# Entry of the Strassen stage of a streaming encoder layer: the order of ScalarE's work, the residual scaling moved to it, weight-ring slots by the order of reading, and a third weight block cast on ScalarE

## The chip, the cores and the metric

One core of a Trainium2 chip. The engines are called as the profile does: PE (TensorE) multiplies matrices, PEld is its weight load, ACT is ScalarE, DVE is VectorE, POOL is GpSimd, and SP only issues DMAs. The metric is the device time of one launch, in microseconds (us), lower is better.

## The reference

One layer for 1024 prompt frames and 32 sample frames. All work around the change lies in the channel sub-layer:

```python
h = x * (1 + sc2) + sh2
f, conv_new = conv_ffn(h, conv_buf, prm['w_up'], prm['b_up'], prm['conv_w'], prm['conv_b'], prm['w_down'])
x = layer_norm(ALPHA * x + g2 * f, prm['ln2_w'], prm['ln2_b'])
# conv_ffn: u = h @ w_up + b_up; causal depthwise conv of width 3 over positions,
#           split in (a, g); (a * gelu_tanh(g)) @ w_down
```

D_MODEL is 1024, the up projection has 5632 columns (44 panels of 128), the down projection has 2816 rows. Ahead of it lie the conditioning, the input projection, windowed attention, the mLSTM and the merge; the change leaves those alone.

## The kernel before, in words

**Numbers in pairs.** All large products are in fp32r with each operand split into a rounded high part and a low rest (high = value rounded, low = value minus high), and three products high*high, high*low, low*high. So each weight block needs two operations: a cast (the high part) and a subtraction (the low part).

**The feed-forward stage.** The 44 up panels form 22 pairs `pi` = 0 to 21, each with one a row (`r` = 0) and one g row (`r` = 1). Pairs 0 to 2 are computed as six plain panels (`SINGLES`, items "u"), called u0 to u5 here. From pair 3 (`PAIR0`) on a pair is one 2x2 Strassen product of seven terms with 512-column weight blocks A11, S1, S2, S3, A12, A22, S4 ("units"). A12 and A22 are plain blocks of the raw panels, like A11; the S blocks are sums that POOL adds first. Pairs 4 and 5, 6 and 7 and so on lie around the down projections "d" (two panels for each four up rows): the order is down 0, pairs 3 and 4, down 1, pairs 5 and 6, down 2, ... down 8, then pairs 19, 20 and 21 without a down projection between them, and then the last two down groups.

**PE** reads the terms of a pair in the order A11, S2, S1, S3, A12, A22, S4 (for pair 3: A11, S2, A12, S3, S1, A22, S4). Each term is two groups of 12 products of 264 columns. In front of the first group of a term PE waits for `w_ready`, the count of units that POOL has finished in its own order; other waits are for a PSUM bank to be free, for `fa_lo` (both halves of the activations that a down projection reads), for `s1_rd` (ACT has copied the A11 term out before A12 is added to the bank) and for `part_rd` and `ts_lo`.

**POOL** works strictly in the order of `PARTS` = A11, S1, S2, S3, A12, A22, S4. For A12 and A22 the cast is done by ACT (`plain_high`, counted in `a_hi`) and POOL only subtracts. `unit_free` waits until the slot of the ring of five (`w_unit`) has been read. The raw panels have two slots; both are given back to SP, which then loads the next, behind the sum for S4.

**ACT** has its program written out: `up_take` copies a plain panel's banks out, `up_tap` makes the conv's last tap, `ffn_gelu`, `ffn_round` (high part of the activations), `h2_full` and `sums_high` (the sums of the input that Strassen needs), `t1_high`; in the loop over pairs `first_take`, `plain_high`, `x_take`, which waits for the A12 term of the pair.

**DVE** has `sums_full`, `t2_low`, the two other conv taps (`ffn_conv`), `ffn_prod`, `ffn_low`, the `*_take` functions of the seven terms, `down_take` (adds a down result to the residual XC) and `residual_scale`, which multiplies the eight rows of XC by ALPHA before the first of them is added to.

There are eight PSUM banks, given out in rotation in the order of `FILLS`; the first group of u4 goes to the bank that held the first group of u2, and so waits for `up_take(2, 0)`.

## Time and profile before

| | |
|---|---|
| median of 3 runs | 1894.92 us (1891.34 to 1895.84) |
| profiled execution, its own time | 1895.71 us |
| span in its trace | 1893.9 us |
| mean granted clock of PE | 0.981 |
| busy | PE 1813.9 us, DVE 1130.8, POOL 862.4, ACT 608.7 |

The span runs from the first to the last instruction; about 1.8 us of the execution lie around it. PE is busy 96% of the span, so what counts are the few stretches in which it is idle and those in which it runs at the lower of its clock levels behind them. All times below are us from the start of the span.

### The profile page before, as it was taken

The page shows a single profiled execution, that of the slowest core. Times are in us where ns is not written, and L with a number is a line of the kernel's source. Part 1 is how long each engine was busy: PE and PEld are TensorE (multiplying, and loading weights), DVE is VectorE, ACT ScalarE, POOL GpSimd, SP SyncE. Part 2 cuts the span into 40 slices and gives each one's busy share as a digit, 9 for nine tenths or more (in the row PEclk, how much of TensorE's full clock was granted, in tenths as well). Part 3 has the DMA queues.
Part 4 walks back from the last instruction along what each step waited for, and adds up shares of the span by engine and source line. Part 5 has one row for each costly group of instructions (what it writes and reads, how often), then busy time and mean ns, then how long its engine had stood idle before and what let it go on. Part 6 is the DMA issues. An engine that isn't in the chain of part 4 may idle for free.

```text
span 1893.9 us, 30909 instructions
## 1 busy us (share of the span) xinstructions
PE 1813.9 (96%) x12255; PEld 1737.0 (92%) x12255; DVE 1130.8 (60%) x2002; ACT 608.7 (32%) x1375; POOL 862.4 (46%) x605
## 2 busy tenths in 40 slices
PE   7999999999999999999999996889999999999984
PEld 6999888888999999899999996889999999999983
DVE  4837875773322324364345869675676668666687
ACT  3213444433222323342111685122222222322345
POOL 0332212212222222133336357297778778877851
PEclk9999999999999999999999998899999999999997
DMA  9443321114334334265333001011111111101112
GB/s 389 167 145 107 120 85 69 57 57 136 97 107 125 123 107 121 84 230 182 125 125 102 12 12 49 23 46 45 45 46 68 39 53 45 68 23 68 45 34 83
DMA packets 78903, 173.44 MB, mean 92 GB/s; under 512 B 9300, under 2 KB 42452, under 8 KB 78632
## 3 DMA queue, kind: packets, MB, share of 16 engines
q1 hardware_dynamic: 55112, 119.63, 18.8%
q10 hardware_dynamic: 23648, 51.84, 7.7%
q8 instruction: 97, 1.59, 0.4%
q14 instruction: 46, 0.38, 0.1%
HBM read 139.21 MB, written 32.24 MB: 91 GB/s over the span
## 4 chain that ended last, share of the span: by engine, by line
PE 84%; DVE 6%; POOL 2%; ACT 2%; DMA 2%; DVEq 2%; issue 2%; ACTq 0%; SPq 0%; POOLq 0%
PE acc L607 37%; PE px L889 12%; PE acc L889 7%; PE px L935 6%; PE acc L935 4%; PE px L854 2%; PE px L678 1%; PE acc L854 1%; PE px L878 1%; PE px L707 1%; PE px L690 1%; PE px L704 1%; PE px L780 1%; PE px L779 1%; PE px L778 1%
## 5 line engine op out<-in xcount | busy, mean ns | idle before, releaser
L607 PE MATMUL acc<-x_hilo_a,w_hilo 128*128 128x352 f32 x4032 | 664.3, 324 | 2.6 <-ACT x_c L1037 1.7
L607 PEld LDWEIGHTS acc<-x_hilo_a,w_hilo 128*128 128x128 f32 x4032 | 643.1, 188 | 10.8 <-issue 10.0
L485 POOL CAST w_hilo<-w_raw 128x1024 fp32r<-128x1024 f32 x73 | 84.8, 1162 | 732.7 <-PE acc L607 624.8
L510 POOL TENSOR_TENSOR w_unit<-w_raw,w_unit 128x512 fp32r<-128x512 f32 x116 | 171.5, 1478 | 70.6 <-ACT w_unit L1371 61.7
L487 POOL TENSOR_TENSOR w_hilo<-w_raw,w_hilo 128x1024 fp32r<-128x1024 f32 x73 | 189.0, 2589 | 5.8
L935 PE MATMUL px<-ffn_act,w_unit 128*128 128x352 f32 x900 | 152.0, 324 | 0.6 <-issue 0.5
L935 PEld LDWEIGHTS px<-ffn_act,w_unit 128*128 128x128 f32 x900 | 145.6, 189 | 1.6 <-issue 1.4
L889 PE MATMUL px<-x_hilo_a,w_unit 128*128 128x264 f32 x1128 | 145.2, 284 | 0.2 <-POOL w_unit L510 0.2
L1774 DVE SCALAR_TENSOR_TENSOR c_state<-c_state,stage,px 128x257 f32<-128x257 f32 x36 | 17.4, 482 | 206.9 <-PE px L780 206.9
L889 PEld LDWEIGHTS px<-x_hilo_a,w_unit 128*128 128x128 f32 x1128 | 140.5, 188 | 0.3 <-issue 0.3
L889 PE MATMUL px<-h_sums,w_unit 128*128 128x264 f32 x828 | 109.2, 287 | 3.5 <-POOL w_unit L510 3.5
L889 PEld LDWEIGHTS px<-h_sums,w_unit 128*128 128x128 f32 x828 | 105.1, 191 | 3.7 <-issue 3.7
L935 PE MATMUL acc<-ffn_act,w_unit 128*128 128x352 f32 x540 | 96.2, 332 | 9.3 <-issue 7.2
L1094 ACT ACTIVATE stage<-acc 128x352 f32<-128x352 f32 x123 | 55.3, 455 | 152.4 <-PE acc L607 148.0
L935 PEld LDWEIGHTS acc<-ffn_act,w_unit 128*128 128x128 f32 x540 | 90.3, 195 | 11.1 <-issue 9.0
L889 PE MATMUL acc<-x_hilo_a,w_unit 128*128 128x264 f32 x696 | 92.6, 289 | 5.8 <-POOL w_unit L510 5.8
L1079 ACT ACTIVATE probs<-probs,neg_max 128x192 f32<-128x192 f32 (+3 forms) x136 | 58.8, 433 | 121.5 <-DVE exp_sink L1647 121.5
L2011 DVE SCALAR_TENSOR_TENSOR x_c<-px,mod,x_c 128x352 f32<-128x352 f32 (+1 forms) x201 | 88.0, 482 | 11.8 <-PE px L935 11.1
L889 PEld LDWEIGHTS acc<-x_hilo_a,w_unit 128*128 128x128 f32 x696 | 89.4, 193 | 5.9 <-ACT u_row_g L1364 5.9
L1597 DVE CUSTOM_DVE_ANT_0 stage<-adaT_ring,silu_bc 128x1024 f32<-128x1024 f32 x64 | 87.0, 1396 | 2.4 <-issue 1.9
L510 POOL TENSOR_TENSOR w_unit<-w_sum,w_unit 128x512 fp32r<-128x512 f32 x57 | 83.6, 1467 | 4.6
L508 POOL CAST w_unit<-w_raw 128x512 fp32r<-128x512 f32 x78 | 73.3, 940 | 26.0 <-issue 11.1
(319 smaller groups left out, 3037.4 us busy)
## 6 DMA issues: line engine op xcount, KB each, us to landing
w_raw<-in_w_panels SPq DMA_DIRECT2D x141, 512.0 KB, 3.3
z_spill<-stage ACTq DMA_DIRECT2D x41, 528.0 KB, 2.7
...
ada_ring<-in_w_ada SPq DMA_DIRECT2D x16, 512.0 KB, 13.3
...
```

Of the source, the lines that this page charges most:

```text
L485: nc.gpsimd.tensor_copy(to[:, 0, :], raw[:, s, :]).then_inc(w_hi, 1)
L487: nc.gpsimd.tensor_tensor(to[:, 1, :], raw[:, s, :], to[:, 0, :].bitcast(F32), ALU.subtract).then_inc(w_ready, 1)
L508: nc.gpsimd.tensor_copy(to[:, 0, :], src).then_inc(w_hi, 1)
L510: nc.gpsimd.tensor_tensor(to[:, 1, :], src, to[:, 0, :].bitcast(F32), ALU.subtract).then_inc(w_ready, 1)
L607: last = mm(acc[:, n, 0:NW], whl[:, slot, wi, k * P:(k + 1) * P], rhs[:, xi, k, n * NW:(n + 1) * NW], start=(k == 0 and j == 0), stop=(k = ...
L854: last = mm(to, w[:, wi, k * P:(k + 1) * P], XA[:, xi, k, n * NW:(n + 1) * NW], start=(k == 0 and j == 0), stop=(k == KT - 1 and j == 2))
L889: last = mm(to, w[:, wi, k * P:(k + 1) * P], x[:, xi, k, q * QN:(q + 1) * QN], start=(start and k == 0 and i == 0), stop=(k == KH - 1 and ...
L935: done = mm(to, w[:, wi, col:col + P], act[:, xi, k, n * NW:(n + 1) * NW], start=(first and k == 0 and q == 0), stop=(last and k == 1 and ...
L1079: A(pb[0:R, hh, j, 0:w], pb[0:R, hh, j, 0:w], ACT.Exp, bias=nmx[0:R, hh, j:j + 1], accum_out=rsum[0:R, hh, j:j + 1])
L1094: A(ST[:, slot, n * NW:(n + 1) * NW], acc[:, n, 0:NW], ACT.Copy).then_inc(acc_free[n], 1)
L1597: V.tensor_tensor_reduce(ST[:, 2 + s, 0:D], adaT[:, i, :], sbc[:, s, :], 1.0, 0.0, ALU.mult, ALU.add, ast[:, i, s:s + 1])
L2011: last = V.scalar_tensor_tensor(XC[:, m, a:b], src[:, a - n * NW:b - n * NW], mod[:, 5, m, s:s + 1], XC[:, m, a:b], ALU.mult, ALU.add)
```

## The change

It has four parts.

1. On ACT, at the entry of the Strassen stage, `up_take(2, n)` comes ahead of `h2_full(3)`, `sums_high(2)` and `sums_high(3)`, and `up_take(1, 2)` ahead of `h2_full(2)`; further down `plain_high` of A12 of pair 3 comes behind `t1_high(1)` and the gelu, ahead of `t1_high(2)` and `t1_high(3)`.
2. The residual scaling of the eight rows of XC goes from DVE (tensor_scalar, two rows at a time) to ACT (Identity with scale and bias, one row at a time), with a semaphore `xc_rdy` on which each `down_row` of the first down projection waits.
3. The ring slots of the weight units: a new unit takes the slot of the one that PE reads first among the five held, no longer the slots in rotation. For pair 3, S4 then waits for the S2 term and no more for S1.
4. From pair 4 on ACT also makes the high part of A11, and POOL waits for it. For the odd pairs 5 to 19 it is cast behind `ffn_gelu(pi - 1)`, for all others (the even ones and 21) right behind `x_take(pi - 1)`.

```diff
+def unit_places():
+    reads = [(item, part) for item in ITEMS[NSING:] for part in (terms(2 * item[1] + item[2]) if item[0] == "p" else (0, 1))]
+    slot, prev, held = {}, {}, {}
+    for r, unit in enumerate(UNIT_RING):
+        if r < NUNIT:
+            slot[unit], prev[unit] = r, None
+        else:
+            prev[unit] = min(held.values(), key=reads.index)
+            slot[unit] = slot[prev[unit]]
+        held[slot[unit]] = unit
+    return slot, prev
...
+        def plain_parts(pi):
+            return ("A12", "A22") if pi == PAIR0 else ("A11", "A12", "A22")
...
             def round_unit(unit, to, src):
                 count = UNIT_READY[unit]
-                if unit[1] in ("A12", "A22"):
-                    pool.wait_ge(a_hi, 2 * (2 * unit[0][1] + unit[0][2] - PAIR0) + (1 if unit[1] == "A12" else 2))
+                pi = 2 * unit[0][1] + unit[0][2]
+                if unit[1] in plain_parts(pi):
+                    pool.wait_ge(a_hi, high_of(pi, unit[1]))
                     pool.sem_inc(w_hi, 1)
...
+            def residual_scale(k):
+                A(XC[:, k, :], XC[:, k, :], ACT.Identity, scale=der[:, 4, k:k + 1], bias=der[:, 5, k:k + 1]).then_inc(xc_rdy, 1)
...
+            up_take(1, 2)
             h2_full(2)
-            up_take(1, 2)
-            h2_full(3)
             up_tap(0, 1)
-            sums_high(2)
-            sums_high(3)
             for n in range(NT):
                 up_take(2, n)
+            h2_full(3)
+            sums_high(2)
             up_tap(1, 0)
+            sums_high(3)
             ffn_gelu(0)
             for n in range(NT):
                 up_take(3, n)
             up_tap(1, 1)
+            for k in range(3):
+                residual_scale(k)
             act.wait_ge(t34_lo, KH)
             act.wait_ge(ts_lo, KH)
             ffn_round(0)
             for n in range(NT):
                 up_take(4, n)
             ffn_gelu(1)
+            residual_scale(3)
             ffn_round(1)
...
+            for k in range(4, KT):
+                residual_scale(k)
+            t1_high(0)
+            t1_high(1)
+            ffn_gelu(2)
+            plain_high(PAIR0, "A12")
+            t1_high(2)
+            t1_high(3)
             act.wait_ge(fc_in, 32)
             for pi in range(PAIR0, 2 * FF):
+                after_down = pi % 2 and PAIR0 < pi < 2 * FF - 2
                 if pi > PAIR0:
+                    if not after_down:
+                        plain_high(pi, "A11")
                     up_tap(pi - 1, 1)
                     up_tap(pi - 1, 0)
-                if pi % 2 and PAIR0 < pi < 2 * FF - 2:
+                if after_down:
                     ffn_gelu(pi - 1)
-                plain_high(pi, "A12")
+                    plain_high(pi, "A11")
+                if pi > PAIR0:
+                    plain_high(pi, "A12")
                 first_take(pi)
...
             def down_row(j, m):
+                if j == 0:
+                    dve.wait_ge(xc_rdy, m + 1)
...
-            residual_scale(0)
             ffn_conv(1, 0)
             ffn_prod(0)
-            residual_scale(1)
             ffn_conv(1, 1)
             ffn_low(0)
             ffn_prod(1)
-            residual_scale(2)
             ffn_conv(2, 0)
             ffn_low(1)
-            residual_scale(3)
```

**First place: ACT at the entry.** In the kernel before, the rows from `h2_full(3)` (h_full) over the two `sums_high` (h_sums) to the first take of u2 (stage, waiting for bank 2) are:

```order
L1419 ACTIVATE h_full<-x_c,der 128x32
L1385 ACTIVATE conv_out<-u_row_g 128x2
L1386 ACTIVATE conv_out<-u_row_g 128x2
L1391 ACTIVATE stage<-u_row_g,ffn_consts_first 128x1058
L1425 ACTIVATE h_sums<-h_full 128x528 [waits ts_rdy]
L1426 ACTIVATE h_sums<-h_full 128x528
L1427 ACTIVATE h_sums<-h_full 128x528
L1425 ACTIVATE h_sums<-h_full 128x528 [waits ts_rdy]
L1426 ACTIVATE h_sums<-h_full 128x528
L1427 ACTIVATE h_sums<-h_full 128x528
L1346 ACTIVATE stage<-ffn_consts_first 128x2 [waits cv_d]
L1356 ACTIVATE stage<-acc,ffn_consts_first 128x352 [waits bk_ready2]
```

In the changed kernel the take of u2 stands behind the tap of u1's half and ahead of the last `h2_full`:

```order
L1409 ACTIVATE conv_out<-u_row_g 128x2
L1410 ACTIVATE conv_out<-u_row_g 128x2
L1415 ACTIVATE stage<-u_row_g,ffn_consts_first 128x1058
L1370 ACTIVATE stage<-ffn_consts_first 128x2 [waits cv_d]
L1380 ACTIVATE stage<-acc,ffn_consts_first 128x352 [waits bk_ready2]
L1380 ACTIVATE stage<-px,ffn_consts_first 128x352 [waits bk_ready3]
L1380 ACTIVATE stage<-px,ffn_consts_first 128x320 [waits bk_ready6]
L1380 ACTIVATE stage<-px,ffn_consts_first 128x32
L1443 ACTIVATE h_full<-x_c,der 128x1024 [waits t34_lo,ts_lo]
L1443 ACTIVATE h_full<-x_c,der 128x32
L1443 ACTIVATE h_full<-x_c,der 128x1024
L1443 ACTIVATE h_full<-x_c,der 128x32
```

The take of u2 has moved ahead of four h_full rows, six h_sums rows and no row that waits for `ts_rdy`.

**Second place: ACT around the first activations.** Before, the rows from the tap of pair 1's gate row to `ffn_round(1)` (ffn_act is written by `ffn_round`) are:

```order
L1391 ACTIVATE stage<-u_row_g,ffn_consts_first 128x1058 [waits pr_rdy]
L1406 ACTIVATE ffn_act<-stage 128x1024 [waits pr_rdy,ts_lo,t34_lo]
L1407 ACTIVATE ffn_act<-stage 128x32
L1346 ACTIVATE stage<-ffn_consts_first 128x2 [waits cv_d]
L1356 ACTIVATE stage<-acc,ffn_consts_first 128x352 [waits bk_ready2]
L1356 ACTIVATE stage<-px,ffn_consts_first 128x352 [waits bk_ready3]
L1356 ACTIVATE stage<-px,ffn_consts_first 128x320 [waits bk_ready4]
L1356 ACTIVATE stage<-px,ffn_consts_first 128x32
L1396 ACTIVATE stage<-stage 128x1058 [waits cv_d]
L1406 ACTIVATE ffn_act<-stage 128x1024 [waits pr_rdy]
L1407 ACTIVATE ffn_act<-stage 128x32
```

After, with the rows of x_c, which are the residual scaling:

```order
L1415 ACTIVATE stage<-u_row_g,ffn_consts_first 128x1058 [waits pr_rdy]
L1454 ACTIVATE x_c<-x_c,der 128x1056 x3
L1430 ACTIVATE ffn_act<-stage 128x1024 [waits pr_rdy,ts_lo,t34_lo]
L1431 ACTIVATE ffn_act<-stage 128x32
L1370 ACTIVATE stage<-ffn_consts_first 128x2 [waits cv_d]
L1380 ACTIVATE stage<-acc,ffn_consts_first 128x352 [waits bk_ready2]
L1380 ACTIVATE stage<-px,ffn_consts_first 128x352 [waits bk_ready3]
L1380 ACTIVATE stage<-px,ffn_consts_first 128x320 [waits bk_ready4]
L1380 ACTIVATE stage<-px,ffn_consts_first 128x32
L1420 ACTIVATE stage<-stage 128x1058 [waits cv_d]
L1454 ACTIVATE x_c<-x_c,der 128x1056
L1430 ACTIVATE ffn_act<-stage 128x1024 [waits pr_rdy]
```

Three scalings stand between the tap and `ffn_round(0)`, and one ahead of `ffn_round(1)`.

**Third place: ACT between pair 5 and pair 6.** w_unit<-w_raw is `plain_high`, the two stage rows with 264 columns are `x_take(5)`, and conv_out begins `up_tap(5, 1)`. Before:

```order
L1371 ACTIVATE w_unit<-w_raw 128x512 [waits term_rdy,raw_in0]
L1406 ACTIVATE ffn_act<-stage 128x1024 [waits bk_ready3,pr_rdy]
L1407 ACTIVATE ffn_act<-stage 128x32
L1346 ACTIVATE stage<-ffn_consts 128x2 [waits cv_d]
L1377 ACTIVATE stage<-px,ffn_consts 128x264 [waits bk_ready4]
L1377 ACTIVATE stage<-px,ffn_consts 128x264 [waits bk_ready5]
L1385 ACTIVATE conv_out<-u_row_g 128x2 [waits bk_free7]
```

After:

```order
L1395 ACTIVATE w_unit<-w_raw 128x512 [waits term_rdy,raw_in0]
L1430 ACTIVATE ffn_act<-stage 128x1024 [waits bk_ready3,pr_rdy]
L1431 ACTIVATE ffn_act<-stage 128x32
L1370 ACTIVATE stage<-ffn_consts 128x2 [waits cv_d]
L1401 ACTIVATE stage<-px,ffn_consts 128x264 [waits bk_ready4]
L1401 ACTIVATE stage<-px,ffn_consts 128x264 [waits bk_ready5]
L1395 ACTIVATE w_unit<-w_raw 128x512 [waits term_rdy,raw_in1]
L1409 ACTIVATE conv_out<-u_row_g 128x2 [waits bk_free7]
```

The new row is the cast of A11 of pair 6, behind both rows of `x_take(5)`.

POOL at the same place (w_sum is the buffer of the sums; the first row is the subtraction for S4 of pair 5, then A11, S1 and S2 of pair 6), before:

```order
L510 TENSOR_TENSOR w_unit<-w_sum,w_unit 128x512 [waits w_hi]
L508 CAST w_unit<-w_raw 128x512 [waits term_rdy,raw_in1,w_ready]
L510 TENSOR_TENSOR w_unit<-w_raw,w_unit 128x512 [waits w_hi]
L518 TENSOR_TENSOR w_sum<-w_raw 128x512 [waits raw_in0,w_ready]
L508 CAST w_unit<-w_sum 128x512 [waits term_rdy,w_sum]
L510 TENSOR_TENSOR w_unit<-w_sum,w_unit 128x512 [waits w_hi]
L518 TENSOR_TENSOR w_sum<-w_sum,w_raw 128x512 [waits w_ready]
L508 CAST w_unit<-w_sum 128x512 [waits bk_ready1,w_sum]
L510 TENSOR_TENSOR w_unit<-w_sum,w_unit 128x512 [waits w_hi]
```

After:

```order
L534 TENSOR_TENSOR w_unit<-w_sum,w_unit 128x512 [waits w_hi]
L534 TENSOR_TENSOR w_unit<-w_raw,w_unit 128x512 [waits a_hi,term_rdy,w_ready,raw_in1]
L542 TENSOR_TENSOR w_sum<-w_raw 128x512 [waits raw_in0,w_ready]
L532 CAST w_unit<-w_sum 128x512 [waits term_rdy,w_sum]
L534 TENSOR_TENSOR w_unit<-w_sum,w_unit 128x512 [waits w_hi]
L542 TENSOR_TENSOR w_sum<-w_sum,w_raw 128x512 [waits w_ready]
L532 CAST w_unit<-w_sum 128x512 [waits bk_ready1,w_sum]
L534 TENSOR_TENSOR w_unit<-w_sum,w_unit 128x512 [waits w_hi]
```

The cast of A11 is gone, and the subtraction for A11, ahead of S1 and S2 in POOL's queue, waits for `a_hi`, the row of ACT above.

## Rows read from the trace of the kernel before

**Rows 1.** The page, part 1: busy time and share of each engine, instructions.
```profile
PE 1813.9 (96%) x12255; PEld 1737.0 (92%) x12255; DVE 1130.8 (60%) x2002; ACT 608.7 (32%) x1375; POOL 862.4 (46%) x605
```

**Rows 2.** Timeline of PE, 1149 to 1265 us (start, length, what, idle before).
```profile
1149.19 5.92 PE L878 MATMUL acc<-x_hilo_a,w_hilo 128*128 128x352 f32 x24 [9.80 <-ACT stage L1356]
...
1181.37 5.62 PE L935 MATMUL acc<-ffn_act,w_unit 128*128 128x352 f32 x18 [7.18 <-issue]
...
1218.94 5.62 PE L889 MATMUL acc<-x_hilo_a,w_unit 128*128 128x264 f32 x24 [5.75 <-POOL w_unit L510]
...
1244.28 5.18 PE L889 MATMUL acc<-h_sums,w_unit 128*128 128x264 f32 x24 [4.53 <-POOL w_unit L510]
...
1264.50 4.09 PE L935 MATMUL px<-ffn_act,w_unit 128*128 128x352 f32 x24 [0.47 <-issue]
```

**Rows 3.** Groups of instructions by line on DVE, 1100 to 1200 us.
```profile
L1922 DVE TENSOR_SCALAR x_c<-x_c,der 128x1056 f32<-128x1056 f32 x8 | 10.6, 1369 | 0.0
```

**Rows 4.** Timeline of DVE, 1161 to 1216 us.
```profile
1161.90 1.66 DVE L1959 TENSOR_TENSOR stage<-stage 128x1058 f32<-128x1058 f32 x1
...
1181.09 0.18 DVE L1966 TENSOR_TENSOR ffn_act<-stage,ffn_act 128x32 fp32r<-128x32 f32 x1
...
1215.36 0.71 DVE L1936 TENSOR_TENSOR stage<-stage,x_hilo_a 128x528 f32<-128x528 f32 x1
```

**Rows 5.** Timeline of ACT, one row of the entry.
```profile
1128.48 1.26 ACT L1391 ACTIVATE stage<-stage,ffn_consts_first 128x1058 f32<-128x1058 f32 x1
```

**Rows 6.** Timeline of POOL, the last two whole up panels.
```profile
1138.29 2.70 POOL L487 TENSOR_TENSOR w_hilo<-w_raw,w_hilo 128x1024 fp32r<-128x1024 f32 x1
...
1154.83 2.73 POOL L487 TENSOR_TENSOR w_hilo<-w_raw,w_hilo 128x1024 fp32r<-128x1024 f32 x1
```

**Rows 7.** Timeline of PE: down 2, pair 7, S2 of pair 8.
```profile
1328.70 3.11 PE L935 MATMUL acc<-ffn_act,w_unit 128*128 128x352 f32 x18
...
1351.74 3.09 PE L889 MATMUL acc<-x_hilo_a,w_unit 128*128 128x264 f32 x24
...
1375.09 3.09 PE L889 MATMUL acc<-h_sums,w_unit 128*128 128x264 f32 x24
```

**Rows 8.** Timeline of ACT, the second x_take of pair 7.
```profile
1366.55 0.48 ACT L1377 ACTIVATE stage<-acc,ffn_consts 128x264 f32<-128x264 f32 x1 [0.99 <-PE acc L889]
```

**Rows 9.** Timeline of POOL, S4 of pair 7 and blocks of pair 8.
```profile
1360.72 0.61 POOL L508 CAST w_unit<-w_sum 128x512 fp32r<-128x512 f32 x1 [2.00 <-PE px L889]
...
1363.45 1.29 POOL L510 TENSOR_TENSOR w_unit<-w_raw,w_unit 128x512 fp32r<-128x512 f32 x1
...
1371.15 1.28 POOL L510 TENSOR_TENSOR w_unit<-w_sum,w_unit 128x512 fp32r<-128x512 f32 x1
...
1372.51 1.29 POOL L518 TENSOR_TENSOR w_raw<-w_raw 128x512 f32<-128x512 f32 x1
...
1373.86 1.53 POOL L508 CAST w_unit<-w_raw 128x512 fp32r<-128x512 f32 x1
...
1375.47 2.20 POOL L510 TENSOR_TENSOR w_unit<-w_raw,w_unit 128x512 fp32r<-128x512 f32 x1
```

**Rows 10.** Timeline of DVE, first DVE tap of pair 7's g row.
```profile
1372.90 2.02 DVE L1945 SCALAR_TENSOR_TENSOR stage<-u_row_g,ffn_consts,stage 128x1058 f32<-128x1058 f32 x1
```

**Rows 11.** Timeline of POOL and PE, pair 21.
```profile
1772.30 0.61 POOL L508 CAST w_unit<-w_raw 128x512 fp32r<-128x512 f32 x1 [1.69 <-issue]
...
1783.92 4.68 PE L889 MATMUL px<-h_sums,w_unit 128*128 128x264 f32 x24 [3.48 <-POOL w_unit L510]
```

**Rows 12.** Timeline of PE: idle stretches elsewhere and the products behind them.
```profile
1096.59 0.83 PE L866 MATMUL px<-ln_sums,ones 128*128 128x352 f32 x2 [1.71 <-DVE ln_sums L1859]
...
1831.11 0.83 PE L863 MATMUL px<-ln_sums_last,ones 128*128 128x352 f32 x2 [2.96 <-POOL ln_sums_last L591]
...
1832.10 2.13 PE L935 MATMUL px<-ffn_act,w_unit 128*128 128x352 f32 x6
...
1870.20 1.51 PE L1000 MATMUL px<-ln_sums_last,ones 128*128 128x352 f32 x2 [2.61 <-POOL ln_sums_last L591]
```

26 lines of the change are left out of this document (10 added, 16 removed).

## Prediction

> **What bounds the kernel now.** I read the page first: PE is busy 96% of the span [rows 1], so only its idle stretches and the slow products behind them can be won. The timeline of PE between 1100 and 1290 us shows four large ones at the entry of the Strassen stage, 9.80, 7.18, 5.75 and 4.53 us [rows 2], together 27.3 us. Behind each PE runs at its lower level: 24 products of 352 columns take 5.92 us, against 4.09 us for 24 with no long wait in front [rows 2]. From 1264 to 1776 us PE has no idle stretch over half a microsecond; then comes one of 3.48 us in pair 21 [rows 11]. In the middle the question is therefore not what can be won but how much slack the suppliers of PE have. For that I read POOL, ACT and DVE beside PE over one pair of pairs (7 and 8).
>
> **The entry: u2 taken earlier.** The 9.80 us end with the take of u2 on ACT. In the new order it comes behind `h2_full(2)` and one tap, near 1138 us. PE is done with u3 at 1139.4 (1149.19 less 9.80), so this wait goes. Two others are late next: POOL has u4's weights at 1140.99 and u5's at 1157.56 [rows 6], which this change doesn't move. So u5 starts at 1157.6 and ends near 1171 (six groups took 25 us before, three take half, some of it cold), where it ended at 1174.2. But neither is worth anything yet: the first down product waits for `fa_lo`, whose last subtraction on DVE ends at 1181.27 [rows 4].
>
> **The scaling moved.** On DVE the eight rows cost 10.6 us there [rows 3]; about 9.1 of them are ahead of that subtraction. On ACT a row of this length costs 1.26 us [rows 5], somewhat less in a sequence, where starts overlap, and three stand between the tap of pair 1 and `ffn_round(0)`, one ahead of `ffn_round(1)`. Step by step: `ffn_prod(0)` ends at 1159.3 instead of 1163.56 [rows 4]; tap 1160.6; three scalings 1164.1; round 1165.3; the takes of u4 and the gelu 1168.0 (meanwhile `ffn_low(0)` on DVE); `ffn_prod(1)` 1169.7; round 1170.9; tap, two conv taps, `ffn_low(1)` about 1177.6. So of 9.1 us removed 3.7 are left; the rest becomes waits of DVE for ACT. Bounds: 1.5 us (all DVE operations contended) to 5.5 (none). The other four scalings lie behind the last tap of u5, where ACT only waits for DVE's down takes, and cost nothing. All XC rows are ready before `down_row` asks. PE is idle about 6 us here, nearly as before.
>
> **A12 of pair 3.** Its cast no longer waits for `t1_high(3)`. What is late next is `first_take(3)`, which still stands behind `t1_high(3)` and without which PE may not add A12 to the bank: `t1_full(3)` ended on DVE at 1216.07 [rows 4], now 3.7 earlier, 1212.4; then `t1_high` 0.65, `first_take` 0.5: A12 starts near 1213.6 instead of 1218.94 [rows 2], 5.3 earlier, and the wait shrinks from 5.75 to about 4.1 us. From there to the end of pair 3 it takes 16.7 us, 0.9 less than before by a shorter cold stretch.
>
> **Ring by order of reading.** S4 of pair 3 no longer waits for S1, so POOL isn't held up there, its sum for S4 ends near 1217, the load of pair 4's panels follows, and pair 4's A11 is ready near 1223. With S2 ready by 1232 the 4.53 us and the slow products behind them (5.18 us [rows 2] against 3.09 [rows 7], that is 2.1) go. Down 1 starts near 1251.2 instead of 1264.50: **13.3 us won by the entry**. Bounds: 10 (the fa_lo chain wins nothing) to 18.
>
> **The third cast on ACT, even pairs.** This is where I expect a loss. Pair 7 starts at 1351.74 [rows 7]; its fifth term, A12, ends 14.6 us later, and ACT's second x_take runs from 1366.55 to 1367.0 [rows 8]. Only behind it does ACT cast A11 of pair 8, ending at 1367.5. POOL, which had A11's subtraction at 1363.45 [rows 9], now starts it at 1367.65, 4.2 us later, and S1 and S2 are queued behind it. The earlier S4 (it waited 2.00 us, rows 9) only makes POOL wait longer. S2 was ready at 1372.43 and PE needed it at 1375.09 [rows 7, 9]: slack 2.65. New chain on POOL: subtraction 1.29, sum 1.29, cast 0.61, subtraction 1.29, sum 1.29 (gaps of 0.08 between them) brings it to 1373.7; the sum starts at 1372.44. That is the phase in which, before, S3 was made: sum at 1372.51, cast 1.53, subtraction 2.20, ending at 1377.67 [rows 9]. Cast and subtraction cost 0.61 and 1.29 when DVE is quiet; here DVE runs its conv taps, 2.02 us the first [rows 10], and they start at the same time as before. So S2 is ready at 1377.6, and PE waits 2.6 to 2.7 us. If neither is stretched, it is ready at 1375.8, a wait of 0.85. I take 2.7, as the phase is the same as in the row.
>
> The Trainium skill ("GPSIMD Engine Reference", Key points) says that GpSimd shares its SBUF interfaces with VectorE and is held up by VectorE instructions with two SBUF inputs. The trace agrees: the cast took 1.53 beside a tap with two SBUF inputs and 0.61 in other rows. By a page that knew no such sharing the loss in the middle would be 7 x 0.85 = 6 us, by this rule it is 7 x 2.7.
>
> Such pairs are 6, 8, ..., 18, seven of them: **18.9 us lost** (bounds 6 and 19.6). Pair 4 is spared: its A11 is bound by the panel's load, and S2 is ready near 1230 to 1231.7 for a need at 1233. In odd pairs A11 is cast after the gelu, 1 to 4 us later than POOL did it, but POOL then has to wait anyway for the down projection to end before A12, by about as much. Down projections start late by the same amount as the pair in front, no more.
>
> **Clock behind these waits.** Idle stretches of 2.61 and 2.96 us were followed by slow products: two in 1.51 us against 0.83 behind one of 1.71; six in 2.13 against 1.02 at full speed (a quarter of 24 in 4.09) [rows 2, 12]. The largest price in rows is the 2.1 behind the 4.53 us, so a 2.7 us wait costs 0 to 2 more. I take 0.75 (1.51 less 0.76 for two products), the value of the nearest length: 7 x 0.75 = **5.3 us lost** (bounds 0 and 14).
>
> **The tail.** In pairs 19 to 21 no down projection lets POOL catch up. S2 of pair 20 comes 5.2 us later on POOL, some of which is got back in operations that DVE no longer stretches; the next panels' load (A11 of pair 21 waited 1.69 us for it, rows 11) and ACT's cast follow. I take **3.3 us lost** by the start of S2 of pair 21 (bounds 1 and 5.2).
>
> **Sum.** -13.3 + 18.9 + 5.3 + 3.3 = +14.2 us on the profiled execution's 1895.71 us, 1909.9; that execution lies 0.8 us over the median of the runs, so 1909.
>
> **Rivals.**
> *The even pairs' wait is small.* DVE's taps and POOL's cast and subtraction miss each other. For it: the first sum of the phase took only 1.29 us although a tap began inside it. Against: the same phase stretched cast and subtraction in every pair of pairs I looked at. Time: -13.3 + 6 + 1 = -6, 1889, about the edge of no change; with half the stretching 1896.
> *The even pairs have no wait at all (faster).* This holds if A11's cast can start before x_take ends, or if POOL's work for pair 8 has more slack than 2.65 us. Against: ACT's program has x_take in front, and the A12 term ends 14.6 us after the pair's start. Then only the entry counts: 1895.7 - 13.3, 1882; with the tail's 3.48 us gone too 1878.
> *The clock falls after each of the seven.* 7 x 2.0 instead of 5.3 adds 8.7: 1918.
> *The change doesn't reach the entry.* `fa_lo` comes as late as before, because ACT with its scalings takes DVE's place: 3.7 less is won, 1913.
> *The other side, in one mechanism:* it is the second of these. The point at which it decides is the moment when POOL has S2 of the even pairs: before 1375.1 on the scale of pair 7 nothing is lost, and each microsecond behind it costs 7.
>
> **Chances.** My case with its two slower neighbours 0.6; small wait 0.22, half of it inside 0.3%; no wait 0.18. A measurement here tells about 0.3% (5.7 us) from no change. So faster 0.19, same 0.21, slower 0.60. The range reaches from 1886, inside the small wait, to 1918; the likeliest case's own range is 1902 to 1918.
>
> **What would show it.** In the trace after: the 9.80 us gone from u4, with waits for POOL of 1.7 and 5 us before u4 and u5 in its place; about 6 us before the first down product near 1177.7; a wait of about 4 us before A12 of pair 3, now put down to ACT's `first_take`; no wait in pair 4; down 1 near 1251. Then, in each of seven even pairs, 2.7 us before S2, released by POOL's subtraction, while POOL itself waited 6 to 7 us for ACT's cast of A11; the period of two pairs and a down projection 66.9 to 69 us instead of 64.2 (before: from 1264.50 to the next one at 1328.70, rows 2, 7). If that period stays at 64.2, the forecast is wrong and the kernel is faster by the entry's 13 us.

## The result: 1.2% slower, with the entry won and the middle lost

The changed kernel takes 1917.39 us in the median (1913.39 to 1920.59), the kernel before 1894.33 (1891.34 to 1895.84): the ratio is 1.0123, with a 95% interval of 1.0098 to 1.0147. Timed once more, beside the experiments, it took 1917.88 us, ratio 1.0121 (1.0106 to 1.0136). The forecast was 1909, in a range of 1886 to 1918; the measured time lies at the upper end of that range, 8 us above the forecast.

The page of the changed kernel (sections 1 and 5 of it; in section 5 the first number behind the count is busy time, the second the mean of one in ns, then the idle time ahead and its releaser). Line numbers are some 24 higher than before; L534 is GpSimd's subtraction, L532 its cast, L542 its sum, L913 the Strassen products, L959 the down products, L1395 the cast on ScalarE. `<-issue` behind an idle stretch means that the profile names no releaser:

```profile
span 1918.8 us, 30954 instructions
PE 1824.0 (95%) x12255; PEld 1747.3 (91%) x12255; DVE 1118.0 (58%) x1994; ACT 626.9 (33%) x1401; POOL 844.3 (44%) x587
L534 POOL TENSOR_TENSOR w_unit<-w_raw,w_unit 128x512 fp32r<-128x512 f32 x116 | 165.9, 1430 | 149.8 <-ACT w_unit L1395 140.9
L913 PE MATMUL px<-h_sums,w_unit 128*128 128x264 f32 x828 | 117.2, 300 | 15.4 <-POOL w_unit L534 15.4
L913 PE MATMUL acc<-h_sums,w_unit 128*128 128x264 f32 x540 | 76.9, 300 | 10.5 <-POOL w_unit L534 10.5
```

The last two rows hold the products with S2 (and those with two other sum blocks), and 25.9 us of idle time ahead of them that GpSimd ended. The timeline of PE in the changed kernel, first the entry (to be laid beside [rows 2]), down 0, A12 of pair 3, S2 of pair 4 and down 1, then S2 of the pairs 6, 8, 10, 18, 20 and 21 (the last row), shows where they lie:

```profile
1159.71 14.10 PE L902 MATMUL px<-x_hilo_a,w_hilo 128*128 128x352 f32 x72 [5.18 <-POOL w_hilo L510]
1180.59 5.34 PE L959 MATMUL acc<-ffn_act,w_unit 128*128 128x352 f32 x18 [6.79 <-issue]
1215.90 4.72 PE L913 MATMUL acc<-x_hilo_a,w_unit 128*128 128x264 f32 x24 [3.99 <-ACT u_row_g L1388]
1235.04 3.09 PE L913 MATMUL acc<-h_sums,w_unit 128*128 128x264 f32 x24
1252.91 4.11 PE L959 MATMUL px<-ffn_act,w_unit 128*128 128x352 f32 x24 [0.22 <-issue]
1302.13 5.62 PE L913 MATMUL px<-h_sums,w_unit 128*128 128x264 f32 x24 [2.62 <-POOL w_unit L534]
1372.32 4.68 PE L913 MATMUL acc<-h_sums,w_unit 128*128 128x264 f32 x24 [2.62 <-POOL w_unit L534]
1440.51 4.67 PE L913 MATMUL px<-h_sums,w_unit 128*128 128x264 f32 x24 [2.62 <-POOL w_unit L534]
...
1713.28 4.62 PE L913 MATMUL px<-h_sums,w_unit 128*128 128x264 f32 x24 [2.62 <-POOL w_unit L534]
1781.48 4.57 PE L913 MATMUL acc<-h_sums,w_unit 128*128 128x264 f32 x24 [2.62 <-POOL w_unit L534]
1808.54 5.38 PE L913 MATMUL px<-h_sums,w_unit 128*128 128x264 f32 x24 [4.88 <-POOL w_unit L534]
```

The 9.80 us ahead of u4 and the 4.53 us in pair 4 are gone (S2 of pair 4 is the fourth row: no wait, 3.09 us), and down 1 starts at 1252.91 instead of 1264.50 [rows 2]. Then each even pair from 6 to 20, eight of them, waits 2.62 us ahead of S2, and its 24 products take 4.57 to 5.62 us instead of 3.09. By the start of S2 of pair 21 the kernel is 24.6 us behind (1808.54 against 1783.92 [rows 11]), and so it ends: a span of 1918.8 against 1893.9. From one down projection to the next (with two pairs between them) it takes 68.2 to 68.3 us where it took 64.1 to 64.2, and 70.2 the first time, from 1252.91 to 1323.14.

The timelines of ScalarE, GpSimd, VectorE and PE of the changed kernel, from pair 7 into pair 8, show the chain that makes the wait:

```profile
1359.51 0.48 ACT L1401 ACTIVATE stage<-acc,ffn_consts 128x264 f32<-128x264 f32 x1 [8.14 <-PE acc L913]
1360.99 0.48 ACT L1401 ACTIVATE stage<-acc,ffn_consts 128x264 f32<-128x264 f32 x1 [0.99 <-PE acc L913]
1361.37 0.62 ACT L1395 ACTIVATE w_unit<-w_raw 128x512 fp32r<-128x512 f32 x1
...
1362.28 1.29 POOL L534 TENSOR_TENSOR w_unit<-w_raw,w_unit 128x512 fp32r<-128x512 f32 x1 [6.99 <-ACT w_unit L1395]
...
1367.06 1.29 POOL L542 TENSOR_TENSOR w_sum<-w_sum,w_raw 128x512 f32<-128x512 f32 x1
1368.41 1.52 POOL L532 CAST w_unit<-w_sum 128x512 fp32r<-128x512 f32 x1
1370.02 2.16 POOL L534 TENSOR_TENSOR w_unit<-w_sum,w_unit 128x512 fp32r<-128x512 f32 x1
...
1367.34 2.13 DVE L1980 SCALAR_TENSOR_TENSOR stage<-u_row_g,ffn_consts,stage 128x1058 f32<-128x1058 f32 x1
1369.54 1.51 DVE L1984 SCALAR_TENSOR_TENSOR stage<-u_row_g,ffn_consts,stage 128x1058 f32<-128x1058 f32 x1
...
1363.70 5.99 PE L913 MATMUL px<-x_hilo_a,w_unit 128*128 128x264 f32 x48
```

ScalarE waits 8.14 us for the A12 products of pair 7, and the cast of pair 8's A11 stands behind both `x_take`. GpSimd sits idle for 6.99 us until that cast is done, then needs seven steps to S2. The last two, cast and subtraction, begin while one of VectorE's two taps is running and take 1.52 and 2.16 us instead of 0.61 and 1.29. The sum ahead of them, which began at 1367.06, before the tap at 1367.34, took its usual 1.29. S2 is ready at 1372.18, PE ran dry at 1369.70.

### The profile page after: what moved, and what is told of

Same layout as the page of the kernel before. It is cut to its first block, busy times and chain, and to the rows that moved or that the text cites. A ratio compares the mean times of both kernels' runs of the same rounds, so it can differ in the third digit from the quotient of the medians.

```text
span 1918.8 us, 30954 instructions
## 1 busy us (share of the span) xinstructions
PE 1824.0 (95%) x12255; PEld 1747.3 (91%) x12255; DVE 1118.0 (58%) x1994; ACT 626.9 (33%) x1401; POOL 844.3 (44%) x587
## 4 chain that ended last, share of the span: by engine, by line
PE 81%; DVE 6%; POOL 5%; ACT 2%; issue 2%; DVEq 2%; DMA 1%; ACTq 0%; SPq 0%; POOLq 0%
PE acc L631 37%; PE px L913 10%; PE acc L913 7%; PE px L959 6%; PE acc L959 4%; POOL w_unit L534 2%; PE px L878 2%; PE px L702 1%; POOL w_sum L542 1%; PE acc L878 1%; POOL w_unit L532 1%; PE px L731 1%; PE px L714 1%; PE px L728 1%; PE px L804 1%
## 5 line engine op out<-in xcount | busy, mean ns | idle before, releaser
L534 POOL TENSOR_TENSOR w_unit<-w_raw,w_unit 128x512 fp32r<-128x512 f32 x116 | 165.9, 1430 | 149.8 <-ACT w_unit L1395 140.9
L959 PE MATMUL px<-ffn_act,w_unit 128*128 128x352 f32 x900 | 150.7, 322 | 0.2 <-issue 0.2
L913 PE MATMUL px<-x_hilo_a,w_unit 128*128 128x264 f32 x1128 | 145.6, 284 | 0.0
L959 PEld LDWEIGHTS px<-ffn_act,w_unit 128*128 128x128 f32 x900 | 144.7, 188 | 0.6 <-issue 0.4
L913 PEld LDWEIGHTS px<-x_hilo_a,w_unit 128*128 128x128 f32 x1128 | 141.3, 189 | 0.0
L913 PE MATMUL px<-h_sums,w_unit 128*128 128x264 f32 x828 | 117.2, 300 | 15.4 <-POOL w_unit L534 15.4
L913 PEld LDWEIGHTS px<-h_sums,w_unit 128*128 128x128 f32 x828 | 112.5, 204 | 16.3 <-issue 16.3
L959 PE MATMUL acc<-ffn_act,w_unit 128*128 128x352 f32 x540 | 95.1, 329 | 8.8 <-issue 7.3
L959 PEld LDWEIGHTS acc<-ffn_act,w_unit 128*128 128x128 f32 x540 | 89.5, 193 | 10.0 <-issue 8.2
L913 PE MATMUL acc<-x_hilo_a,w_unit 128*128 128x264 f32 x696 | 91.9, 288 | 4.0 <-ACT u_row_g L1388 4.0
L2046 DVE SCALAR_TENSOR_TENSOR x_c<-px,mod,x_c 128x352 f32<-128x352 f32 (+1 forms) x201 | 88.4, 482 | 11.7 <-PE px L959 10.7
L913 PEld LDWEIGHTS acc<-x_hilo_a,w_unit 128*128 128x128 f32 x696 | 89.0, 192 | 4.2 <-ACT u_row_g L1388 4.2
L534 POOL TENSOR_TENSOR w_unit<-w_sum,w_unit 128x512 fp32r<-128x512 f32 x57 | 89.3, 1567 | 4.6
L913 PE MATMUL acc<-h_sums,w_unit 128*128 128x264 f32 x540 | 76.9, 300 | 10.5 <-POOL w_unit L534 10.5
```

The costliest lines, as they stand in the source:

```text
L534: nc.gpsimd.tensor_tensor(to[:, 1, :], src, to[:, 0, :].bitcast(F32), ALU.subtract).then_inc(w_ready, 1)
L913: last = mm(to, w[:, wi, k * P:(k + 1) * P], x[:, xi, k, q * QN:(q + 1) * QN], start=(start and k == 0 and i == 0), stop=(k == KH - 1 and ...
L959: done = mm(to, w[:, wi, col:col + P], act[:, xi, k, n * NW:(n + 1) * NW], start=(first and k == 0 and q == 0), stop=(last and k == 1 and ...
L2046: last = V.scalar_tensor_tensor(XC[:, m, a:b], src[:, a - n * NW:b - n * NW], mod[:, 5, m, s:s + 1], XC[:, m, a:b], ALU.mult, ALU.add)
```

## The experiments

Twelve runs, in three groups, each group on one chip of its own and with the kernel before beside it. The first has A11 on GpSimd, A11 alone on ScalarE, A11 ahead of the takes and the old slots (the kernel before took 1894.10 us there). The second has the slots alone, the scaling on VectorE, `ffn_low(1)` first and the split first (1893.80). The third has the cast between the takes, the later cast, the scaling late and the changed kernel again (1894.84). Ratios are to the kernel before of the same group, with their 95% intervals. Differences between kernels of two groups, and sums of such differences, are good to 2 or 3 us only.

### Where the loss is

**A11 back on GpSimd**, the rest of the change kept:

```
-            return ("A12", "A22") if pi == PAIR0 else ("A11", "A12", "A22")
+            return ("A12", "A22")
...
-                    if not after_down:
-                        plain_high(pi, "A11")
...
-                    plain_high(pi, "A11")
```

> The changed kernel with one part undone: the A11 casts are back on GpSimd, the ScalarE order, the residual scaling on ScalarE and the new slots stay. Theory: the whole loss is the A11 cast that stands behind the second x_take in ScalarE's order. GpSimd sat idle until 1362.28 in the changed kernel's trace while the panels had landed by about 1357 and the slot (S1 of the pair before) was read by 1354.9, so GpSimd casts A11 at about 1357, S2 is ready near 1368 and TensorE, which comes to it at 1369.7, no longer waits. The eight waits of 2.62 us and the 1.6 us of slower products behind each go (33.8 us), the tail gives back about 2: 1881 to 1885 us, 10 to 13 under the kernel before. Rival: the waits come from the new slots or from GpSimd beside VectorE, and stay: 1905 us or more.

Measured: 1878.54 us, ratio 0.9928 (0.9909 to 0.9947). GpSimd and PE of this kernel at the same place, then down 0 and S2 of pair 21:

```profile
1348.33 0.61 POOL L532 CAST w_unit<-w_raw 128x512 fp32r<-128x512 f32 x1 [1.26 <-DMA w_raw<-in_w_panels]
...
1356.73 1.30 POOL L534 TENSOR_TENSOR w_unit<-w_sum,w_unit 128x512 fp32r<-128x512 f32 x1
...
1355.49 5.99 PE L913 MATMUL px<-x_hilo_a,w_unit 128*128 128x264 f32 x48
1361.32 3.09 PE L913 MATMUL acc<-h_sums,w_unit 128*128 128x264 f32 x24
...
1178.52 5.34 PE L959 MATMUL acc<-ffn_act,w_unit 128*128 128x352 f32 x18 [6.79 <-issue]
...
1767.84 3.18 PE L913 MATMUL px<-h_sums,w_unit 128*128 128x264 f32 x24 [2.65 <-POOL w_unit L534]
```

```profile
1300.00:1760.00 460.00, 459.93 (x3468) 459.71 (x3468) 303.24 (x517) 113.85 (x245) 372.48 (x289) 1.00 0.15 51
```

GpSimd now casts A11 as the panel lands, S2 is ready at 1358.03, 3.3 us ahead of the need. Between 1300 and 1760 us PE is busy all but 0.07 us (the row of that stretch, above: its length, then the busy time of PE, PEld, DVE, ACT and POOL, PE's granted clock, the DMA share and GB/s). The other three parts together win 15.6 us (1894.1 less 1878.54), and the third cast costs 38.9 (1917.39 less 1878.54). The two profiled executions are 42.1 us apart (spans of 1918.8 and 1876.7), and the rows account for 38.9 of these: eight waits, 21.0; the slower products behind them, 13.5; and 4.4 at pair 21, whose wait fell from 4.88 to 2.65 us and its products from 5.38 to 3.18. Another 1.8 us stood already at down 1 (1252.91 against 1251.11). That the rows give the same 38.9 as the medians is chance: the profiled execution of the changed kernel was the slowest of its four. The item at pair 21, larger than I had thought, is most of the 2.5 us by which the kernel came out under the expectation.

**Only the A11 cast moved**, on the kernel before:

```
-                if unit[1] in ("A12", "A22"):
+                if unit[1] in plain_parts(pi):
...
+                    if not after_down:
+                        plain_high(pi, "A11")
                     up_tap(pi - 1, 1)
...
                     ffn_gelu(pi - 1)
+                    plain_high(pi, "A11")
```

> The kernel before with only the A11 casts moved to ScalarE. Theory: the cast behind the second x_take alone makes the waits ahead of S2 of every even pair (2.62 us and 1.6 us of slower products, eight times, 33.8 us) and some 3 at the last pairs, and the entry stays as it was: 1925 to 1932 us. Rival: without the new slots the A11 cast was held by its slot until 1360.7 anyway, so that it moves only 0.7 us and the wait is small: 1895 to 1905 us.

Measured: 1928.95 us, ratio 1.0182 (1.0167 to 1.0197). The same 2.62 us stand ahead of S2 of the even pairs, with the old slots too; PE's timeline of this kernel, pairs 8 and 20:

```profile
1380.85 4.68 PE L896 MATMUL acc<-h_sums,w_unit 128*128 128x264 f32 x24 [2.62 <-POOL w_unit L517]
...
1790.05 4.68 PE L896 MATMUL acc<-h_sums,w_unit 128*128 128x264 f32 x24 [2.64 <-POOL w_unit L517]
```

The cast alone loses 34.9 us. The slots have no part in the wait; the rival falls. The 4 us less than 38.9 fit pair 21: the kernel before already waited there (3.48 us, products 4.68 [rows 11]), so the cast adds only 2.0 (4.86 and 5.29 here).

**A11 on ScalarE, but ahead of the two takes** of the pair before:

```
-                    if not after_down:
-                        plain_high(pi, "A11")
...
+                if pi < 2 * FF - 1 and not ((pi + 1) % 2 and pi + 1 < 2 * FF - 2):
+                    plain_high(pi + 1, "A11")
                 x_take(pi)
```

> The changed kernel with A11 still cast on ScalarE, but for the even pairs and the last one ahead of the two x_take of the pair before, in the 8.1 us in which ScalarE waited there. Theory: only the place in ScalarE's order costs, not the engine: the cast runs at about 1357 as the panel lands, S2 is ready near 1367.5, no wait at S2: 1880 to 1884 us, and not slower than with A11 on GpSimd. Rival: ScalarE's cast and GpSimd's wait for it cost by themselves (semaphore step, GpSimd beside VectorE), waits of 1 us or more stay at S2 with their slower products: 1895 us or more.

Measured: 1881.06 us, ratio 0.9932 (0.9918 to 0.9947). ScalarE's timeline at the cast:

```profile
1346.81 0.63 ACT L1395 ACTIVATE w_unit<-w_raw 128x512 fp32r<-128x512 f32 x1 [5.24 <-DMA w_raw<-in_w_panels]
...
1349.80 0.48 ACT L1401 ACTIVATE stage<-acc,ffn_consts 128x264 f32<-128x264 f32 x1 [2.27 <-PE acc L913]
```

The wait that used to end with the A12 products now holds a wait for the DMA first, and the cast fits between. S2 of the even pairs no longer waits. So the engine isn't the cause, the place in its order is. The kernel is not faster than with A11 on GpSimd either (the intervals overlap): GpSimd had the time. S2 of pair 21 waits 4.07 us here, against 2.65.

### How the wait and the clock behind it grow

**The cast between the two takes**, 1.48 us earlier than behind both:

```
                 for q in range(2):
+                    if q and pi < 2 * FF - 1 and not ((pi + 1) % 2 and pi + 1 < 2 * FF - 2):
+                        plain_high(pi + 1, "A11")
                     act.wait_ge(*ready(("x", pi, q)))
...
-                    if not after_down:
-                        plain_high(pi, "A11")
```

> The changed kernel with the A11 cast of the even pairs and of the last one between the two x_take of the pair before, about 1.4 us earlier than behind both. The wait ahead of S2 should shrink from 2.62 to about 1.2 us. If the clock still falls behind a wait of that length, as it did behind all eight of 2.62, the next 24 products take 4.7 us as before and only 8 x 1.4 us are won: about 1906 us. If it holds, another 8 x 1.6 us come: about 1893 us.

Measured: 1884.37 us, ratio 0.9946 (0.9930 to 0.9963). Both expectations miss it, by 9 and by 22 us. ScalarE, GpSimd and PE of this kernel:

```profile
1350.63 0.62 ACT L1395 ACTIVATE w_unit<-w_raw 128x512 fp32r<-128x512 f32 x1
...
1357.69 0.61 POOL L532 CAST w_unit<-w_sum 128x512 fp32r<-128x512 f32 x1
1358.39 2.18 POOL L534 TENSOR_TENSOR w_unit<-w_sum,w_unit 128x512 fp32r<-128x512 f32 x1
...
1360.71 3.16 PE L913 MATMUL acc<-h_sums,w_unit 128*128 128x264 f32 x24 [0.27 <-POOL w_unit L534]
```

The wait is 0.27 us, not 1.2: besides the 1.48, the cast of S2 isn't stretched (0.61 instead of 1.52 us, another 0.91), since it begins at 1357.69, ahead of VectorE's tap at 1358.08, though the tap starts inside it; the subtraction, which begins inside the tap, takes 2.18 as before. The sum of the two, 2.39, is what the wait lost (2.62 less 0.27 is 2.35). Behind so short a wait the products take 3.16 us: the clock holds. One cast that begins ahead of the neighbour's operation is worth over half of the move.

**The cast later**: two repeats of it, each with a drain, ahead of it.

```
+                if part == "A11" and (pi % 2 == 0 or pi == 2 * FF - 1):
+                    for _ in range(2):
+                        A(wu[:, UNIT_SLOT[item, part], 0, :], raw[:, p % 2, 0:HALF], ACT.Copy)
+                        act.drain()
```

> The changed kernel with two idle repeats of the A11 cast, each with a drain, ahead of it for the even pairs and the last one, so that S2 is ready 1.2 to 2 us later and the waits grow from 2.62 to 4 to 4.6 us. If what a wait costs in clock is one amount, the time grows by the waits alone: 1927 to 1933 us. If a longer wait costs more clock (behind the 4.53 us of the kernel before the 24 products took 5.18, 0.5 more than behind 2.62), 4 us more: 1931 to 1937 us.

Measured: 1937.00 us, ratio 1.0221 (1.0206 to 1.0236), 19.1 above the changed kernel on the same chip. PE's timeline at pairs 8 and 10:

```profile
1372.64 5.62 PE L913 MATMUL acc<-h_sums,w_unit 128*128 128x264 f32 x24 [4.03 <-POOL w_unit L534]
1378.06 1.91 PE L913 MATMUL acc<-x_hilo_a,w_unit 128*128 128x264 f32 x12
...
1444.03 4.47 PE L913 MATMUL px<-h_sums,w_unit 128*128 128x264 f32 x24 [4.03 <-POOL w_unit L534]
```

All eight waits are 4.02 or 4.03 us. They account for 11.2 us (8 x 1.40), pair 21's for 0.5; the other 7.4 us come mostly as slower products: after five of the eight waits the next 24 take 5.5 to 5.6 us and the 12 behind them can be slow too (1.91 against 1.61), after three they take 4.5 to 4.7. So behind waits of one length the price is either 1.4 to 1.6 us or some 2.5, and with the longer waits the second value comes more often: five times in eight, against once in eight in the changed kernel. On average it grows with the wait. The second expectation holds, at the upper end of its range.

**The changed kernel again**, beside these two:

> The changed kernel itself once more, beside the two that move its A11 cast, to have the three on one chip: 1913 to 1920 us.

Measured: 1917.88 us, as above; the waits are 2.62 us in this trace too.

### What the entry's parts are worth

**The slots alone**, on the kernel before:

```
-UNIT_SLOT = {unit: r % NUNIT for r, unit in enumerate(UNIT_RING)}
+UNIT_SLOT, UNIT_PREV = unit_places()
```

> The kernel before with only the new slots (a block of weights takes the slot that is read first). Theory: the wait of 4.53 us at S2 of pair 4 and its slower products (4.53 and some 2.1) go, everything else stays: 1886.5 to 1889 us. Rival: the wait at S2 of pair 4 comes from GpSimd's own work there and stays for the most part, so that the slots are worth under 2 us without the earlier casts: 1892.5 to 1895 us.

Measured: 1884.99 us, ratio 0.9953 (0.9938 to 0.9968), 8.8 us faster than before, 1.5 better than the theory's best. In the traces, pair 4 gives the 6.6 us of the theory: no wait at S2, and its products at 3.09. Part of the rest is the clock's, 1.15 at down 0, whose first 18 products take 4.47 us here and 5.62 before [rows 2], and 0.54 at A12 of pair 3 (5.08 and 5.62). **The other entry edits with the old slots** (A11 on GpSimd):

```
-            prev[unit] = min(held.values(), key=reads.index)
-            slot[unit] = slot[prev[unit]]
+    slot = {unit: r % NUNIT for r, unit in enumerate(UNIT_RING)}
+    prev = {unit: UNIT_RING[r - NUNIT] if r >= NUNIT else None for r, unit in enumerate(UNIT_RING)}
```

> The same as the first kernel of this series (A11 on GpSimd) but with the slots of the kernel before, so that only the ScalarE order at the entry, the residual scaling on ScalarE and A12's early cast are left of the change. Theory: of the entry's gain 6.8 us came from the slots (a wait at S2 of pair 4, with its slower products, comes back), the rest stays: 1886 to 1890 us. Rival: the slots did nothing that the early casts did not do already: within 1.5 us of the first kernel.

Measured: 1889.11 us, ratio 0.9971 (0.9961 to 0.9981). It is 10.6 us above the kernel with both. PE's timelines, down 0 and A12 of pair 3 with the slots alone, then S2 of the pairs 4 and 21 with the old slots:

```profile
1181.55 4.47 PE L950 MATMUL acc<-ffn_act,w_unit 128*128 128x352 f32 x18 [7.16 <-issue]
...
1217.77 5.08 PE L904 MATMUL acc<-x_hilo_a,w_unit 128*128 128x264 f32 x24 [5.82 <-POOL w_unit L525]
```

```profile
1239.10 4.59 PE L905 MATMUL acc<-h_sums,w_unit 128*128 128x264 f32 x24 [4.54 <-POOL w_unit L526]
...
1777.35 4.67 PE L905 MATMUL px<-h_sums,w_unit 128*128 128x264 f32 x24 [3.18 <-POOL w_unit L526]
```

The slots take away the wait in pair 4 (4.54 us with the old ones, 4.53 before [rows 2]); the early casts alone don't shorten it. They do a little more: the way from one down projection to the next takes 64.1 us on average with the old slots, here and before, and 63.9 with the new ones and A11 on GpSimd, some 2 us in all from down 1 to down 8; and S2 of pair 21 waits 3.18 us against 2.65, with products of 4.67 against 3.18. Alone, the two parts give 8.8 and 5.0 us, 13.8 against 15.6 together; the 1.8 between is within what these times can tell.

**The residual scaling back on VectorE**, in its old places, with the rest of the entry kept and A11 on GpSimd:

```
-            for k in range(3):
-                residual_scale(k)
             act.wait_ge(t34_lo, KH)
...
+            residual_scale(0)
             ffn_conv(1, 0)
             ffn_prod(0)
+            residual_scale(1)
...
```

> The first kernel of this series (A11 on GpSimd) with the residual scaling back on VectorE in its old places. Theory: VectorE then does 10.6 us more between 1150 and 1182 us and has 4.8 us of idle time there to hide them, ScalarE does 4.9 us less ahead of its last tap; down 0 starts 3 to 5 us later: 1881.5 to 1884 us. Rival: the two chains were equally long and the scaling's engine does not matter: within 1.5 us of 1878.5.

Measured: 1883.90 us, ratio 0.9945 (0.9930 to 0.9959), 5.4 us above A11 on GpSimd alone. VectorE's and PE's timelines of it:

```profile
1163.44 2.83 DVE L1953 TENSOR_SCALAR x_c<-x_c,der 128x1056 f32<-128x1056 f32 x2
...
1173.97 3.46 DVE L1953 TENSOR_SCALAR x_c<-x_c,der 128x1056 f32<-128x1056 f32 x2
...
1181.40 5.53 PE L959 MATMUL acc<-ffn_act,w_unit 128*128 128x352 f32 x18 [9.58 <-issue]
1216.90 4.71 PE L913 MATMUL acc<-x_hilo_a,w_unit 128*128 128x264 f32 x24 [4.03 <-ACT u_row_g L1388]
```

Down 0 starts at 1181.40 against 1178.52 with the scaling on ScalarE; 0.6 of these 2.9 us stood already before the up projection, so the move wins 2.2 there. A12 of pair 3 starts 3.1 us later (1216.90 against 1213.83) and S2 of pair 21 still 3.3 (1771.16 against 1767.84), so hardly anything is added between. Then come 2.4 us of clock: 5.62 us for the 24 products of that S2 here, 3.18 there, behind waits of 2.71 and 2.65. So of the 5.4 us some 2.4 may be the clock's luck in one execution and not the scaling's. The earlier take of u2 and the earlier cast of A12 weren't run alone; what each is worth stays open.

### Further along the same chain

**`ffn_low(1)` ahead of `ffn_conv(2, 0)`** on VectorE, since the first down product waits for it (A11 on GpSimd):

```
+            ffn_low(1)
             ffn_conv(2, 0)
-            ffn_low(1)
```

> The first kernel of this series (A11 on GpSimd) with one more edit: on VectorE ffn_low(1), which down 0 waits for, stands ahead of ffn_conv(2, 0). Theory: down 0 starts as low(1) ends, some 5.5 us earlier, but the first A12 products wait for VectorE's t1_full(3), which wins only the 2.9 us that VectorE had idled for TensorE behind 1182; the rest becomes a longer wait there: 1875 to 1876.5 us. Rival 1: VectorE is the bound all through the entry and nothing is won: 1878 to 1879. Rival 2: all 5.5 us arrive: 1873.

Measured: 1875.81 us, ratio 0.9905 (0.9891 to 0.9920). PE's timeline of it:

```profile
1173.97 3.15 PE L959 MATMUL acc<-ffn_act,w_unit 128*128 128x352 f32 x18 [1.40 <-issue]
...
1195.85 4.09 PE L959 MATMUL px<-ffn_act,w_unit 128*128 128x352 f32 x24 [1.76 <-DVE x_c L2043]
1210.38 5.09 PE L913 MATMUL acc<-x_hilo_a,w_unit 128*128 128x264 f32 x24 [4.59 <-ACT u_row_g L1388]
```

The 6.8 us ahead of down 0 shrink to 1.4, and a new wait for VectorE's takes appears in the middle of it; A12 of pair 3 starts 3.45 us earlier (1213.83 to 1210.38). The time is 2.7 us lower; the intervals of the ratios overlap (0.9891 to 0.9920 and 0.9909 to 0.9947), so this is shown by the rows better than by the times. The other part of PE's 5.4 us turned into waits for VectorE's chain.

**Only one scaling ahead of `ffn_round(1)`** besides:

```
-            for k in range(3):
-                residual_scale(k)
...
-            residual_scale(3)
+            residual_scale(0)
             ffn_round(1)
             up_tap(2, 0)
+            for k in range(1, 4):
+                residual_scale(k)
```

> The kernel with A11 on GpSimd and low(1) ahead of conv(2, 0), and one more edit: on ScalarE only one residual scaling stands ahead of round(1), the other three behind the tap of pair 2's row 0; the split of the last single panel keeps its place. Theory: VectorE's chain to the first A12 products was set by ScalarE's round(0) and wins up to 2 us: 1873.5 to 1875.5 us. Rival: VectorE itself is the bound from 1155 us on: within 1 us of 1875.8. If it is slower, the gain of the kernel with the split moved was lost to the scalings and not to the low sums.

Measured: 1875.62 us, ratio 0.9900 (0.9885 to 0.9915): the same as before this edit. A12 of pair 3 starts at 1210.59, as in the kernel above (1210.38). The theory's range ends 0.1 us below the measured time, so the time alone doesn't separate the two; the start of A12, which didn't move, speaks for the rival, that VectorE is the bound there.

**The split of the last single panel ahead of the last two low sums** besides both (the expectation counts the edit just above as one of its two):

```
-                if kt % 2:
-                    split(P_FFN + 4 + kt // 2)
+                if kt in (1, 2):
+                    split(P_FFN + 3 + kt)
```

> The same with two more edits: on ScalarE all but one of the first four residual scalings stand behind the tap of pair 2's row 0, and on GpSimd the split of the last single panel stands ahead of the last two low sums. Theory: the wait of 5.5 us ahead of the last up panel goes, the chain of ScalarE and VectorE ahead of down 0 loses 1 to 2 us, and what arrives at the first A12 products is again what VectorE's chain wins, 1 to 3 us beyond the kernel with low(1) first: 1872.5 to 1875 us. Rival: the late low sums hold ffn_round(0) (it waits for them) and what is won ahead is lost there: no better than low(1) first, or slower.

Measured: 1878.01 us, ratio 0.9917 (0.9901 to 0.9934). The 5.4 us ahead of the last up panel shrink to 0.26, and 8.72 stand ahead of down 0 instead, which starts at 1173.49 against 1173.70. The rival's outcome, no better, holds, and the intervals overlap; whether the late low sums are its cause, as the rival has it, is not shown.

The kernels with `ffn_low(1)` first and the split in its place, 1875.8 and 1875.6 us, beat both of the case: 18 to 19 us under the kernel before, 42 under the changed one.

## Why the prediction was right, and where it was short

The side and the mechanism came as forecast; the size was short, 23.1 us lost where 14.2 were expected, and the time is inside the range by 0.6 us only.

- **The wait ahead of S2.** Forecast: 2.6 to 2.7 us in pairs 6 to 18, while GpSimd waits 6 to 7 us for ScalarE. Found: 2.62 us in each of the seven, 18.3 us against 18.9, with 6.99 us of GpSimd's idle time. The stretched cast and subtraction, read off the phase in which S3 stood before [rows 9], came as read (1.52 and 2.16). The period between down projections came out at 68.2 us, in the range of 66.9 to 69. Without the stretch the wait would have been 0.85 us; the kernel with the cast between the takes shows it at work, as the wait fell by 2.35 us where the cast moved by 1.48. The Trainium skill ("GPSIMD Engine Reference", Key points) names this contention, with VectorE instructions that have two SBUF inputs. The trace of the changed kernel agrees, and it shows that the order of the starts decides. Between 1270 and 1760 us, all 36 of GpSimd's weight casts and all 26 of its subtractions that began while such an operation was running on VectorE were stretched (to 1.10 to 1.68 and 2.08 to 2.19 us). The 36 in which such an operation began only later were not, nor were the 116 beside none or beside operations that read PSUM (0.61, and 1.27 to 1.30).
- **The clock behind these waits: the mis-sized term.** Forecast 0.75 each, 5.3 us. Measured in the changed kernel: 5.62 less 3.09 once, about 1.6 (4.68 less 3.09) six times, together some 12 us. The granted clock, the last but two of the columns below, was 0.62 in the 4.5 us behind the wait of pair 8 and 1.00 ahead of and behind them. I had taken the price from two products behind an idle stretch [rows 12] (and 1.51 less the 0.83 of the faster rows would be 0.68; the 0.76 stands in no row); 24 products stand behind S2, and the fall lasts beyond two. Nor was 2.1 the largest price in the rows: behind the 5.75 us ahead of A12 of pair 3 stand 24 products in 5.62 us [rows 2], 2.5 above 3.09, and pair 6 then paid just that. The bound of 14 held it, and the rival with the clock falling after each (2.0 each) was nearer. With the measured size the sum gives 1916.

```profile
1363.70:1369.70 6.00, 6.00 (x50) 5.78 (x48) 3.81 (x6) 3.45 (x7) 5.71 (x5) 1.00 0.00 0
1372.30:1376.80 4.50, 4.48 (x24) 4.50 (x25) 0.43 (x1) 1.04 (x2) 4.15 (x4) 0.62 0.01 4
1376.80:1391.40 14.60, 14.60 (x122) 14.60 (x121) 11.15 (x15) 3.58 (x8) 13.04 (x11) 1.00 0.27 93
```

- **The entry.** Forecast 13.3 us by down 1, found 11.6 (1264.50 less 1252.91); but 0.8 of the difference was there before the up projection (the last products of the norm start at 1097.35, 1096.59 before [rows 12]). Measured from there the entry won 12.4 us here and 12.7 with A11 on GpSimd. Down 0, forecast near 1177.7, came at 1180.59 here and at 1178.52 with A11 on GpSimd. The entry's parts: A12 of pair 3 waited 3.99 us, released by `first_take`, as forecast (4.1). Ahead of u5 there were 5.18 us; u4 didn't wait in this run: PE was late, as the first 24 products of the up projection had taken 6.76 us, and with A11 on GpSimd, where they took 4.25, u4 waited 1.74. The slots: forecast 6.6, found 6.6 in pair 4 and 8.8 in the time. The scaling: forecast 3.7, measured 2.2 at down 0.
- **The tail.** Forecast 3.3, found 5.7 from down 8 to S2 of pair 21. I had spread the delay of pair 20 over "got back" operations; it has the same 2.62 us and 1.5 of clock as the seven before it (4.1), and pair 21 waits 1.4 us longer (4.88 against 3.48 [rows 11]).
- **Together**, the forecast's steps missed by +1.7 (entry), -0.6 (waits), +6.7 (clock), +2.4 (tail), and by 0.2 elsewhere in the middle and 0.3 behind S2 of pair 21: 10.7, which leads from 1909.9 to the 1920.6 of the profiled execution. The median is 3.2 us below that. By the profiled execution, the slowest of the four, the rival with the clock falling each time was short too.
- **The rivals.** "The even pairs' wait is small" fell: cast and subtraction were stretched in each of the eight. "No wait at all" named its condition: the cast can start before x_take ends. Three kernels with that condition met (GpSimd; ahead of the takes; between them) came out at 1878.5, 1881.1 and 1884.4, where the rival put 1878 to 1882; the last still has waits of 0.27 us, and 4.68 at pair 21. "The change doesn't reach the entry" (3.7 us less won) is partly borne out in this trace: down 0 starts only 0.8 us earlier than before, and by down 1 the entry is 1.7 us short of the forecast; with A11 on GpSimd it reached the forecast of 13.3 (13.4). The chances of these don't quite add up: a small wait at 0.22, half of it within 0.3%, and no wait at 0.18 give 0.29 for faster and 0.11 for the same, not 0.19 and 0.21.
